# Context tiles loaded and modulated in the last decoder layer, and projected ahead of the token tiles

**Trace summary.** One profiled execution on the slowest core, in us unless ns is written; L12 is line 12 of the kernel. 1 busy time (PEld: TensorE's weight loads), 2 busy tenths in 40 slices (PEclk: granted clock), 3 DMA queues, 4 the chain that ended last, 5 costly groups with the idle time before them and its releaser, 6 DMA issues.

```text
span 2642.9 us, 24167 instructions
## 1 busy us (share of the span) xinstructions
PE 2321.8 (88%) x8140; PEld 1485.7 (56%) x8140; DVE 1527.7 (58%) x3681; ACT 742.8 (28%) x2120; POOL 586.3 (22%) x526
## 2 busy tenths in 40 slices
PE   8999999999989998998997777777889987778776
PEld 6678888876878886566443333322674433233222
DVE  3743642255446412446777678776447677777774
ACT  2232100122220003324333333432324333333332
POOL 0000000000000000003443544534014443534531
PEclk9999999999999999999999999999999999999999
DMA  7315587442438754217999999999649999999996
GB/s 294 129 36 219 190 311 267 176 152 80 162 117 311 299 192 153 110 64 297 420 420 419 418 412 421 406 420 421 248 182 421 420 420 421 416 414 415 411 421 259
DMA packets 92317, 777.43 MB, mean 294 GB/s; under 512 B 10273, under 2 KB 11425, under 8 KB 11937
## 3 DMA queue, kind: packets, MB, share of 16 engines
q0 software_dynamic: 73728, 536.90, 49.2%
q1 hardware_dynamic: 18464, 238.99, 23.8%
HBM read 774.80 MB, written 1.05 MB: 294 GB/s over the span
## 4 chain that ended last, share of the span: by engine, by line
DMA 27%; PE 18%; POOL 7%; DVE 5%; issue 3%; ACT 2%; ACTq 0%
DMA weight_ring<-tables,arena 16%; DMA arena<-tables,arena 11%; PE misc L1355 6%; POOL arena L1511 4%; POOL weight_ring L1511 3%; PE tile L295 3%; PE tile L1281 3%; PE tile L308 2%; DVE weight_ring L1485 1%; DVE arena L1485 1%; PE tile L1631 1%; PE tile L1630 1%; PE misc L1654 1%; PE tile L318 1%; ACT arena L1437 0%
## 5 line engine op out<-in xcount | busy, mean ns | idle before, releaser
L1355 PE MATMUL misc<-arena 128*128 128x512 f32 x1216 | 582.0, 615 | 140.4 <-ACT arena L1437 140.4
L1511 POOL DMA_INDIRECT arena<-tables,arena x304 | 327.1, 1076 | 1037.1 <-DVE arena L1133 887.3
L1355 PE MATMUL misc<-weight_ring,arena 128*128 128x512 f32 x832 | 395.0, 613 | 110.7 <-ACT arena L1437 110.4
L1485 DVE CUSTOM_DVE_ANT_0 arena<-arena,memT 128x1024 f32<-128x1024 f32 x304 | 371.2, 1224 | 186.8 <-DMA arena<-tables,arena 183.9
L1355 PEld LDWEIGHTS misc<-arena 128*128 128x128 f32 x1216 | 224.8, 193 | 430.4 <-ACT arena L1437 226.2
L295 PE MATMUL tile<-xT,weight_ring 128*128 128x256 f32 x1792 | 388.6, 379 | 0.0
L295 PEld LDWEIGHTS tile<-xT,weight_ring 128*128 128x128 f32 x1792 | 340.3, 190 | 47.9 <-issue 1.8
L1511 POOL DMA_INDIRECT weight_ring<-tables,arena x208 | 256.3, 1232 | 426.3 <-DVE arena L1133 363.3
L1485 DVE CUSTOM_DVE_ANT_0 weight_ring<-weight_ring,memT 128x1024 f32<-128x1024 f32 x208 | 254.2, 1224 | 150.5 <-DMA weight_ring<-tables,arena 149.7
L1355 PEld LDWEIGHTS misc<-weight_ring,arena 128*128 128x128 f32 x832 | 151.1, 192 | 328.1 <-ACT arena L1437 185.8
L1423 ACT ACTIVATE arena<-arena 128x2 f32<-128x2 f32 x256 | 52.2, 204 | 812.3 <-DVE arena L1485 812.2
(11 more groups left out here) (257 smaller groups left out, 2279.8 us busy)
## 6 DMA issues: line engine op xcount, KB each, us to landing
weight_ring<-panels SPq DMA_DIRECT2D x110, 2048.0 KB, 7.9
arena<-tables,arena POOLq DMA_INDIRECT x304, 15.0
weight_ring<-tables,arena POOLq DMA_INDIRECT x208, 18.8
arena<-c_rows SPq DMA_DIRECT2D x2, 1024.0 KB, 21.1
cst<-consts SPq DMA_DIRECT2D x1, 1224.0 KB, 26.8
xT<-acts SPq DMA_DIRECT2D x1, 1024.0 KB, 5.0
memT<-acts SPq DMA_DIRECT2D x1, 1024.0 KB, 11.5
arena<-acts SPq DMA_DIRECT2D x1, 1024.0 KB, 6.6
```

The source lines that it names most:

```text
L1355: ins = nc.tensor.matmul(M[2 * a + b][:, :], diag[:, s % NDIAG, :], slot(rows, s)[:, D + b * 512:D + (b + 1) * 512], start=first_row, stop ...
L1485: nc.vector.tensor_tensor_reduce(out=u, in0=u, in1=ht[:, n // PH, :], scale=1.0, scalar=0.0, op0=ALU.mult, op1=ALU.add, accum_out=dot[:, c ...
L1511: pool.indirect_dma_start(slot(rows, s), None, tables, bass.IndirectOffsetOnAxis(idx[:, n % 2, k:k + 1], 0)).then_inc(landing(rows, s), 16)
```

**Timings so far.**

| | before |
|---|---|
| median of 3 runs | 2645.32 us (2645.03 to 2645.89) |
| profiled execution, its own time | 2644.71 us |
| its span | 2642.9 us |
| TensorE busy | 2321.8 us, 88% |
| VectorE busy | 1527.7 us, 58% |
| ScalarE busy | 742.8 us, 28% |
| mean HBM and DMA traffic | 294 GB/s |

**Task.**

```python
x = first_block(x, mem, ...)                    # ends with h = layer_norm(ALPHA * h + ff)
mc = silu(c_ctx) @ w_mod[0] + b_mod[0]          # modulation of the context, layer 0
csh1, csc1 = parts 0 and 1 of mc
hx = x * (1.0 + sc1) + sh1                      # tokens, [1024 features, 256]
hc = ctx * (1.0 + csc1) + csh1                  # context, [1024 features, 256]; needs nothing of x
z  = hx @ w_in                                  # 384 query, 256 key/value, 64 rope columns
zc = hc @ w_in[:, 384:]                         # key/value and rope columns only
```

**Patch.** The context is loaded and modulated in the last layer of the first block, into the same place. The +1.0 on the scale parts of the modulation is added at the end of each layer instead of at the start of the third block. The context columns of tiles zi 3 to 5 become three tiles of their own, zc 0 to 2, each 256 columns wide, which TensorE computes first in the third block; zi 3 to 5 shrink to 256 columns. ScalarE empties the zc tiles between the token chunks that it writes.

```diff
@@ -92,7 +92,7 @@
             + stage("squares", 1, per=2))
 
 
-BC_TILES = ([("zi", i) for i in range(6)] + [("uq", i) for i in range(12)] + [("kn", i) for i in range(8)]
+BC_TILES = ([("zc", i) for i in range(3)] + [("zi", i) for i in range(6)] + [("uq", i) for i in range(12)] + [("kn", i) for i in range(8)]
             + [("vm", i) for i in range(8)]
             + [t for h in range(MH) for t in [("sc", 2 * h), ("sc", 2 * h + 1)]
                + ([("pt", 2 * h - 2), ("pt", 2 * h - 1)] if h else [])]
@@ -570,6 +570,7 @@
         conv_w = va[:, VEC_A["conv_w"]].rearrange("p (f j) -> p f j", f=CF)
         w_low = va[:, VEC_A["w_low"]].rearrange("p (k n) -> p k n", k=KD)
         w_a2 = va[0:RANK, VEC_A["w_a2"]]
+        hh = cut(B_MEM, "h", "p (f t) -> p f t", f=KD)
 
         for layer in range(DEPTH):
             first = layer == 0
@@ -588,6 +589,10 @@
                                 sp.dma_start(cst[:, :], consts).then_inc(sem("const_landed"), 16)
                                 sp.dma_start(mask[:, :], mask_in).then_inc(sem("const_landed"), 16)
                             sp.dma_start(cut(A_MEM, "cs"), c_rows).then_inc(sem("c_landed"), 16)
+                        if layer == DEPTH - 1 and A_PANELS[j] == ("fi", 4):
+                            Reader(sp, A_TILES).full("ox", KD - 1)
+                            sp.dma_start(hh[:, :, T:2 * T], acts[2].rearrange("p (f t) -> p f t", f=KD)
+                                         ).then_inc(sem("ctx_landed"), 16)
 
                     if first:
                         sp.dma_start(xT[:, :], acts[0]).then_inc(sem("x_landed"), 16)
@@ -849,6 +854,12 @@
                             rd.read_wait("fi", 2 * i - 7)
                         ins = nc.scalar.activation(sg[:, i % 4, :], rd.full("fi", 2 * i)[:, 0:T], ACT.Silu)
                         rd.free(ins, "fi", 2 * i)
+                    if layer == DEPTH - 1:
+                        act.wait_ge(sem("ctx_landed"), 16)
+                        for f in range(KD):
+                            nc.scalar.activation(hh[:, f, T:2 * T], hh[:, f, T:2 * T], ACT.Identity,
+                                                 scale=mod4[:, 0, KD + f, 1:2], bias=mod4[:, 0, f, 1:2]
+                                                 ).then_inc(sem("hc_made_ctx"), 1)
                     sqrt_table()
                     squares_act(act, head + 2)
 
@@ -1040,7 +1051,12 @@
                     dve.wait_ge(sem("mod_summed"), 12)
                     dst = modT[:, layer * 96:(layer + 1) * 96].rearrange("p (j c) -> p j c", c=2)
                     nc.vector.tensor_tensor(dst, mod_sum,
-                                            va[:, VEC_A["b_mod"]].unsqueeze(2).broadcast_to([P, 48, 2]), ALU.add)
+                                            va[:, VEC_A["b_mod"]].unsqueeze(2).broadcast_to([P, 48, 2]), ALU.add
+                                            ).then_inc(sem("mod_made"), 1)
+                    dve.wait_ge(sem("mod_made"), 1)
+                    for part in (1, 4):
+                        at = slice(layer * 96 + part * 2 * KD, layer * 96 + (part + 1) * 2 * KD)
+                        nc.vector.tensor_scalar(modT[:, at], modT[:, at], 1.0, None, ALU.add)
             clear_semaphores()
 
 
@@ -1515,7 +1531,6 @@
 
         rows_b = Buffers(BC_PANELS, 0)
         rows_c = Buffers(BC_PANELS, 1, rows_b.total)
-        hh = cut(B_MEM, "h", "p (f t) -> p f t", f=KD)
         cq = cut(B_MEM, "cq", "p (f t) -> p f t", f=3)
         ckv = cut(B_MEM, "ckv", "p (f t) -> p f t", f=2)
         kr = cut(B_MEM, "kr", "p (f t) -> p f t", f=2)
@@ -1543,7 +1558,7 @@
         yg = cut(C_MEM, "yg", "p (f t) -> p f t", f=KD)
         invcnt = cst[:, CONST["invcnt"]].rearrange("p (g t) -> p g t", g=GROUPS)
 
-        def folded_act(act, nth, i, dst, signal, summed=None):
+        def folded_act(act, nth, i, dst, signal, summed=None, beside=None):
 
             if summed is not None:
                 act.wait_ge(sem("norm_shift"), summed + 1)
@@ -1551,6 +1566,8 @@
             act.wait_ge(sem("norm_variance"), nth + 1)
             nc.scalar.activation(sd, sd, ACT.Sqrt, bias=eps[:, 0:1]).then_inc(sem("norm_sd"), 1)
             for f in range(KD):
+                if beside:
+                    beside(f)
                 act.wait_ge(sem("norm_scaled"), KD * nth + f + 1)
                 nc.scalar.activation(dst[:, f, 0:T], xc[:, f, :], ACT.Identity, scale=fold[:, i, 0, f:f + 1],
                                      bias=fold[:, i, 1, f:f + 1]).then_inc(sem(signal), 1)
@@ -1573,14 +1590,11 @@
         with nc.Block() as block:
             @block.sync
             def _(sp):
-                def ctx_and_rows(j):
-                    if j == AHEAD:
-                        sp.dma_start(hh[:, :, T:2 * T], acts[2].rearrange("p (f t) -> p f t", f=KD)
-                                     ).then_inc(sem("ctx_landed"), 16)
+                def rows_done(j):
                     if len(B_PANELS) <= j < len(B_PANELS) + SLOTS:
                         sp.wait_ge(sem("row_used"), max(rows_b.last[("far", 2 * (j % SLOTS) + h)] for h in range(2)) + 1)
 
-                stream(sp, BC_PANELS, BC_TILES, DEPTH * len(A_PANELS), False, ahead=AHEAD, ahead_of=ctx_and_rows)
+                stream(sp, BC_PANELS, BC_TILES, DEPTH * len(A_PANELS), False, ahead=AHEAD, ahead_of=rows_done)
                 for a in range(TT):
                     sp.wait_ge(sem("out_made"), KD * (a + 1))
                     sp.dma_start(out[:, a * KD * P:(a + 1) * KD * P], outh[:, a, :, :].rearrange("p f t -> p (f t)")
@@ -1593,18 +1607,21 @@
                 e = PE(pe, BC_PANELS, BC_TILES)
                 rd = Reader(pe, BC_TILES)
                 w = e.panel("zi", 0)
+                w1 = e.panel("zi", 1)
+                e.feature_tiles(w[:, 3 * KD * P:], "zc", 0, 1, KD, hh[:, :, T:2 * T], T)
+                e.feature_tiles(w1, "zc", 1, 2, KD, hh[:, :, T:2 * T], T)
                 e.several_tiles(w, "zi", range(3), KD, hh, T, lambda k: pe.wait_ge(sem("h_made"), k + 1))
-                e.feature_tiles(w[:, 3 * KD * P:], "zi", 3, 1, KD, hh, 2 * T,
-                                lambda k: pe.wait_ge(sem("hc_made_ctx"), k + 1))
-                w = e.panel("zi", 1)
-                e.feature_tiles(w, "zi", 4, 1, KD, hh, 2 * T)
+                e.feature_tiles(w[:, 3 * KD * P:], "zi", 3, 1, KD, hh, T)
+                w = w1
+                e.feature_tiles(w, "zi", 4, 1, KD, hh, T)
                 for f in range(3):
                     pe.wait_ge(sem("lsq_made"), f + 1)
                     ins = nc.tensor.matmul(M[0][:, 0:T], ones[:, :], sq[:, f, :], start=(f == 0), stop=(f == 2))
                 ins.then_inc(sem("rms_filled"), 1)
-                e.feature_tiles(w[:, KD * P:], "zi", 5, 1, KD, hh, 2 * T)
+                e.feature_tiles(w[:, KD * P:], "zi", 5, 1, KD, hh, T)
                 for f in range(2):
                     pe.wait_ge(sem("lsq_made"), f + 4)
+                    pe.wait_ge(sem("csq_made"), f + 1)
                     ins = nc.tensor.matmul(M[1][:, :], ones[:, :],
                                            sq[:, 3 + 2 * f:5 + 2 * f, :].rearrange("p a t -> p (a t)"),
                                            start=(f == 0), stop=(f == 1))
@@ -1703,12 +1720,20 @@
             def _(act):
                 rd = Reader(act, BC_TILES)
                 act.wait_ge(sem("fold_made"), 1)
-                folded_act(act, 0, 0, hh, "h_made")
-                act.wait_ge(sem("ctx_landed"), 16)
-                for f in range(KD):
-                    nc.scalar.activation(hh[:, f, T:2 * T], hh[:, f, T:2 * T], ACT.Identity,
-                                         scale=mod_part(0, 1, f, 1), bias=mod_part(0, 0, f, 1)
-                                         ).then_inc(sem("hc_made_ctx"), 1)
+
+                def context(i):
+
+                    bank = rd.full("zc", i)
+                    if i < 2:
+                        nc.scalar.activation(sq[:, 4 + 2 * i, :], bank[:, 0:T], ACT.Square).then_inc(sem("csq_made"), 1)
+                        rd.free(nc.scalar.activation(ckv[:, i, T:2 * T], bank[:, 0:T], ACT.Copy), "zc", i)
+                    else:
+                        nc.scalar.activation(kr[0:ROPE, 0, T:2 * T], bank[0:ROPE, 0:T], ACT.Copy
+                                             ).then_inc(sem("kr_made"), 1)
+                        rd.free(nc.scalar.activation(kr[0:ROPE, 1, T:2 * T], bank[ROPE:2 * ROPE, 0:T], ACT.Copy), "zc", i)
+
+                folded_act(act, 0, 0, hh, "h_made", beside=lambda f: context((0, 1)[f // 4]) if f in (0, 4) else None)
+                context(2)
                 for i in range(3):
                     bank = rd.full("zi", i)
                     nc.scalar.activation(sq[:, i, :], bank[:, 0:T], ACT.Square).then_inc(sem("lsq_made"), 1)
@@ -1717,15 +1742,14 @@
                 kept_act(0)
                 for i in range(2):
                     bank = rd.full("zi", 3 + i)
```

(16 more changed lines are left out.)

**After the run.** The kernel needs nearly the same time, 0.23% less.

| | before | after |
|---|---|---|
| median of 22 runs each, same chip | 2646.10 us (2643.73 to 2650.94) | 2641.19 us (2638.20 to 2646.58) |
| ratio | 1 | 0.9977, 95% interval 0.9971 to 0.9983 |
| profiled execution, its own time | 2644.71 us | 2638.77 us |
| its span | 2642.9 us | 2637.0 us |
| TensorE's last instruction ahead of the barrier ends | 1009.39 us | 1009.58 us |

The kernel is faster by 0.23%, or 6.1 us (4.5 to 7.7 us by the interval). The two medians differ by 4.9 us, which the interval holds as well, so the runs alone give the gain only to within about 1.6 us. In the two profiled executions the stage that was changed ends 6.14 us earlier, and everything behind it takes as long as before within 0.2 us.

The account below looks back on a forecast made before the run. TensorE was taken as the bound once started; 1011.7 + 1.8 + 3 x 10.4 + 3.0 of statistics gave 1047.7 us against 1054.4, 6.7 us less, hence 2638.6 us, between 2636.4 and 2641.6 us.

Parts of the forecast that it names:

- the sum: Third block up to the statistics' end: 1011.7 + 1.8 + 3 x 10.4 + 3.0 us, 6.7 us less than before.
- TensorE starts: Behind the barrier ahead of the third block: TensorE starts near 1011.7 us instead of 1017.70 us.
- cost of the low clock in the context tiles: First tiles behind the barrier: a cold clock costs about 1.8 us, as at the barrier one layer earlier.
- token tiles at full speed: Third block, first 48 token instructions: 10.4 us instead of the 13.10 us before the change.
- end of the statistics: End of the changed stage in the third block: 1047.7 us, against 1054.4 us before.
- the long gap let the granted clock fall to 0.50 of full speed: Kernel before, behind the third block's barrier: first 48 instructions took 13.10 us instead of 10.4, a cost of 2.7 us.
- the token chunks, delayed by the reads of the context tiles, would still come in time: Third block: chunks, all written by 1021.73 us before, come at most 1 to 2 us later, covered by the tiles' pace.
- the earlier load would fall where TensorE does not wait: Last layer, feed-forward stage: the 1 MB load and 8 ScalarE operations fall where TensorE does not wait for them.
- everything behind shifts along: Behind the statistics: all later work shifts along with the 6.7 us gain.
- The prediction's way to a slower kernel: Last layer: added load and longer tail delay TensorE's panels, gathers lose the rest, 2648 us; slower by over 0.2%: 0.04.

**Why the prediction was right, and which of its terms was off.**

**Main cause.** The kernel is 6.1 us faster (ratio 0.9977, 0.9971 to 0.9983) because TensorE now does the context's 48 instructions while VectorE and ScalarE still finish the layer norm of the tokens. Behind the barrier ahead of the third block TensorE used to stand idle for 8.3 us, and then its work was the chain up to the end of the statistics (the sums of squares behind the projections) at 1054.4 us. Now its idle time is 2.67 us and the statistics end at 1048.3 us. Both halves of the change are needed: with the early load and modulation alone the ratio was 1.0001 (0.9992 to 1.0010), and with the new order alone 1.0006 (0.9997 to 1.0015), as TensorE then waits for the context's landing instead of the tokens.

**The size.** The prediction summed 6.7 us, for 2638.6 us in a range of 2636.4 to 2641.6 us, and the measured median is 2641.19 us, near the upper end. Of the 2.6 us between the two, 0.6 us are an error of the sum: in the traces the stage's end moved by 6.14 us. Another 0.8 us come from the starting point, as the kernel before, in the runs made beside it, had a median of 2646.10 instead of 2645.32 us. The last 1.2 us lie within the spread of the runs: the two medians differ by 4.9 us, where the traces and the ratio give 6.1 us. The median lies 0.4 us inside the range while runs of one kernel differ by 7 us, so that it fell inside is in part luck. The account of the stage:

| term | predicted | measured |
|---|---|---|
| TensorE starts | near 1011.7 us | 1012.25 us |
| cost of the low clock in the context tiles | 1.8 us | 1.9 us (12.29 against 10.36 us) |
| token tiles at full speed | 10.4 us | 10.36 us |
| end of the statistics | 1047.7 us | 1048.27 us |

**The step that missed** is the start, 0.55 us too early. The prediction took the barrier one layer earlier (2.31 us idle) as the model for this one. The changed kernel idles 2.67 us here, because its last layer has more semaphores to clear: with two names left out of the clearing the idle time was 2.30 us again and the rest of the stage the same. The other 0.19 us of the later start came before the barrier, and 0.14 us of them were there at the first barrier already (513.39 against 513.25 us). A smaller slip is the cost of the low clock. The prediction's own figures (64 instructions in 15.74 us, 13.8 us at full rate) give 1.9 us and not the 1.8 us that it used, and 1.9 us was measured.

**The clock.** The prediction took from the trace that the long gap let the granted clock fall to 0.50 of full speed, which is 1.2 GHz, and that this made 10.4 us of token tiles last 13.1 us. That was right: with 16 instructions of idle work added in the gap and nothing else changed, the clock stayed at 1.00 (2.4 GHz) and the tiles took 10.63 us. So the 6.14 us split into about 5.4 us of idle time filled (8.31 to 2.67 us, less the 0.19 us of later start), and 0.8 us of clock cost saved (2.74 to 1.93 us); 0.1 us goes off again, as 96 narrow instructions take that much longer than the 48 wide ones. It was not chiefly a gain of clock, as the idle work shortened the stage by only 2.5 us.

**Nothing given back.** The prediction said that the token chunks, delayed by the reads of the context tiles, would still come in time. They came 1.9 us later, at 1023.7 us, and the context tiles ended at 1024.5 us. It said that the earlier load would fall where TensorE does not wait. The trace shows the 1 MB landing in 13.3 us in the feed-forward stage, with no wait of TensorE for a panel there. And it said that everything behind shifts along: 1588.5 us from the statistics to the end before, 1588.7 us after. That these two agree so closely is in part luck, as the same stretch took 1590.5 to 1597.3 us in the single profiled executions of the four other kernels, none of which changes anything there. That the gain is kept rests on the 22 runs of each kernel (4.5 to 7.7 us).

The prediction's way to a slower kernel was a last layer delayed by the added load and the longer tail. From the first barrier to TensorE's last instruction ahead of the next, that layer took 496.14 us before and 496.19 us after. Other executions of kernels without the added work in it took 494.6 us, so the trace would not show a delay of a microsecond. With the early load and modulation alone the whole time was at most 2.6 us longer by its interval, while this way needs about 9.4 us (the 6.7 us won and 2.7 us more).

**What to carry to other kernels.**

Behind a barrier, look for work of the bound engine that needs nothing of the chain that is still being finished, and bring its operands ahead of the barrier as well: either move alone can be worth nothing, since the other operand then ends the same wait. A gap costs more than its length when TensorE's clock falls in it, 8.3 us idle plus 2.7 us here, and what refills it pays some of that cost itself. For work that is moved, a barrier is part of the bill: count what was added to its clearing.

**What the runs showed of the hardware.**

The granted clock did not follow the idle time ahead of a stretch alone. After 2.30 us of idle time at the barrier ahead of the third block, the clock fell in the changed kernel with two names fewer to clear (12.29 us for 48 instructions that take 10.36 us at full speed). It stayed at 1.00 in the kernel before with 16 instructions of idle work behind the same 2.30 us. In the first of the two it was 1.00 through the gap and fell only when TensorE was at work again:

```profile
1009.45:1011.70 2.25, 0.00 (x0) 0.00 (x0) 0.00 (x0) 0.00 (x0) 0.00 (x0) 1.00 0.00 0
1011.75:1014.75 3.00, 3.00 (x9) 2.48 (x10) 2.48 (x9) 0.89 (x2) 0.00 (x0) 0.63 0.70 177
```

So the cost of a gap of this size fell on the work behind it, and what decides whether it falls at all stays open here. At the barrier one layer earlier 64 instructions took 15.74 us in all six profiled kernels.

At the seam ahead of the pooling stage, where no kernel was changed, the same 64 instructions took 14.05 us before, after and with the new order alone, 15.50 us with the idle work in the gap, 16.98 us with the early load alone, and 16.96 us in the changed kernel with two names fewer to clear. The chain of the kernel before, then that of the kernel with the early load alone, then windows of the latter:

```profile
1877.84 14.05 PE tile L308 x64
```

```profile
1879.18 16.98 PE tile L308 x64
```

```profile
1878.00:1881.00 3.00, 1.82 (x4) 1.51 (x5) 1.93 (x9) 2.41 (x7) 0.00 (x0) 0.55 1.00 426
1881.00:1884.00 3.00, 3.00 (x8) 2.36 (x7) 0.00 (x0) 3.00 (x10) 0.00 (x0) 0.50 1.03 437
```

TensorE starts there after short bursts and waits, and the clock was 1.00 or 0.50 by execution. That is up to 2.9 us, half of what the whole change won. Runs of one kernel differ by 7 us, and this seam may be part of why; that is not shown, as each kernel was profiled once. An effect of this size needs many paired runs, or the trace of its own stage. The Trainium skill, "TensorE: Matmul & The Clock Gate", Part 1, says that how many matmuls of a kernel run slow differs between runs of that kernel, and advises against fitting to one count. The traces fit that at this seam, by the 14.05, 15.50, 16.96 and 16.98 us in kernels with the same code there, though no two of them are runs of one kernel. At the first barrier, with its 15.74 us six times, nothing varied.
